# Seven sums of squares of an RMSNorm, folded by VectorE ahead of one ones-matmul each

**Profiler page.** One profiled execution on the slowest core, in us unless ns is written; L12 is line 12 of the kernel. 1 busy time (PEld: TensorE's weight loads), 2 busy tenths in 40 slices (PEclk: granted clock), 3 DMA queues, 4 the chain that ended last, 5 costly groups with the idle time before them and its releaser, 6 DMA issues.

```text
span 3168.5 us, 53809 instructions; the slowest of 8 cores (3163.7 to 3168.5 us)
## 1 busy us (share of the span) xinstructions
PE 3089.9 (98%) x18776; PEld 1688.8 (53%) x18776; DVE 1800.2 (57%) x2745; ACT 1167.6 (37%) x1742; POOL 517.3 (16%) x712
## 2 busy tenths in 40 slices
PE   6999999999999999999999999988999999999997
PEld 2554454555455545556777777754555445545553
DVE  3666666661576157615575656667663476438632
ACT  2343333440444044303454545554441444134411
POOL 0000000000000000003666666760000000000000
PEclk9999999999999999999999999999999999999998
DMA  9242231653455444443010010143535485344422
GB/s 197 105 124 101 75 116 51 114 125 86 93 131 125 90 95 126 119 109 112 12 32 15 20 26 18 27 112 75 90 77 133 104 125 149 101 107 125 107 50 90
DMA packets 64371, 292.32 MB, mean 92 GB/s; under 512 B 10224, under 2 KB 39792, under 8 KB 44528
## 3 DMA queue, kind: packets, MB, share of 16 engines
q0 software_dynamic: 16224, 124.26, 22.0%
q1 hardware_dynamic: 46592, 147.74, 14.4%
q10 hardware_dynamic: 1296, 16.88, 1.3%
HBM read 329.93 MB, written 81.63 MB: 130 GB/s over the span
## 4 chain that ended last, share of the span: by engine, by line
PE 93%; DVE 2%; DMA 2%; issue 1%; ACT 1%; POOL 0%; another core or an unknown queue 0%; DVEq 0%; ACTq 0%; POOLq 0%
PE bank L839 19%; PE bank L823 19%; PE bank L817 19%; PE bank L737 10%; PE bank L964 10%; PE bank L971 5%; PE bank L751 4%; PE bank L995 2%; PE bank L1021 2%; PE bank L911 2%; DMA A_wci<-conv_in 1%; PE bank L768 1%; DMA F_w<-ffn_up 1%; PE bank L698 0%; PE bank L713 0%
## 5 line engine op out<-in xcount | busy, mean ns | idle before, releaser
L817 PE MATMUL bank<-F_xn,F_w 128*128 128x458 bf16 (+2 forms) x3168 | 676.5, 357 | 4.0 <-DVE F_t L1485 2.1
L823 PE MATMUL bank<-F_xn,F_w 128*128 128x456 bf16 (+2 forms) x3168 | 676.0, 357 | 4.1 <-DVE F_a L1474 4.0
L839 PE MATMUL bank<-F_a,F_wd 128*128 128x456 bf16 (+2 forms) x3168 | 614.1, 355 | 0.0
L823 PEld LDWEIGHTS bank<-F_xn,F_w 128*128 128x128 bf16 x3168 | 309.1, 98 | 308.4 <-issue 9.5
L817 PEld LDWEIGHTS bank<-F_xn,F_w 128*128 128x128 bf16 x3168 | 309.9, 98 | 306.5 <-issue 7.3
L839 PEld LDWEIGHTS bank<-F_a,F_wd 128*128 128x128 bf16 x3168 | 308.7, 97 | 300.2
L1191 ACT ACTIVATE F_t<-F_t 128x456 f32<-128x456 f32 (+2 forms) x396 | 230.6, 582 | 641.5 <-DVE F_t L1485 641.3
L1474 DVE TENSOR_TENSOR F_a<-bank,F_t 128x456 bf16<-128x456 f32 (+2 forms) x396 | 250.2, 632 | 270.1 <-ACT F_t L1191 268.6
L1525 DVE TENSOR_TENSOR F_x<-bank,F_x 128x456 f32<-128x456 f32 x144 | 91.0, 632 | 487.2 <-PE bank L839 487.2
L964 PE MATMUL bank<-C_hn,C_w 128*128 128x512 bf16 x1536 | 360.7, 379 | 2.0 <-DVE C_kt L1581 2.0
L737 PE MATMUL bank<-A_xn,A_wci 128*128 128x458 bf16 (+2 forms) x1728 | 343.5, 358 | 4.1 <-DVE A_xn L1388 3.3
(11 more groups left out here) (99 smaller groups left out, 2291.3 us busy)
## 6 DMA issues: line engine op xcount, KB each, us to landing
F_w<-ffn_up POOLq DMA_DIRECT2D x66, 1024.0 KB, 9.9
F_wd<-ffn_down POOLq DMA_DIRECT2D x24, 1408.0 KB, 11.5
F_x<-x_d SPq DMA_DIRECT2D x15, 1832.0 KB, 11.9
x_d<-A_x ACTq DMA_DIRECT2D x9, 1832.0 KB, 5.8
x_d<-F_x SPq DMA_DIRECT2D x9, 1832.0 KB, 10.7
A_x<-x_tiles SPq DMA_DIRECT2D x8, 1832.0 KB, 11.4
x_d<-D_xs SPq DMA_DIRECT2D x6, 1832.0 KB, 6.5
out<-F_x SPq DMA_DIRECT2D x6, 1832.0 KB, 6.3
```

Of the source, the lines that this page charges most:

```text
L817: mm = e.matmul(bank[cu % 2][:, 0:n + 2], lhsT=w[:, c, q * 128:(q + 1) * 128], rhs=b["xn"][:, c, m0:m0 + n + 2], start=(c == 0), stop=(c = ...
L823: mm = e.matmul(bank[2 + cu % 2][:, 0:n], lhsT=w[:, c, (2 + q) * 128:(3 + q) * 128], rhs=b["xn"][:, c, 1 + m0:1 + m0 + n], start=(c == 0), ...
L839: mm = e.matmul(bank[DB[u % 3]][:, 0:n], lhsT=b["wd"][wn % 2][:, c, q * 128:(q + 1) * 128], rhs=b["a"][:, c, m0:m0 + n], start=(c == 0), s ...
```

**Old kernel.**

| what | us |
|---|---|
| time, median of 3 runs (range) | 3170.61 (3169.96 to 3170.61) |
| the profiled execution's own time | 3170.05 |
| span of its slowest core (all cores 3163.7 to 3168.5) | 3168.5 |
| TensorE matmul busy | 3089.9 (98%) |
| VectorE busy | 1800.2 (57%) |
| ScalarE busy | 1167.6 (37%) |
| TensorE's share of the chain that ended last | 93% |

**Computes.**

```python
def rmsnorm(x, w):
    xf = x.astype(jnp.float32)
    y = xf * lax.rsqrt(jnp.mean(xf * xf, axis=-1, keepdims=True) + EPS)
    return (y * w.astype(jnp.float32)).astype(x.dtype)

def conv_ffn(xn, w_up, conv_w, conv_b, w_down):
    g, u = jnp.split(xn @ w_up, 2, axis=-1)
    g = dwconv3(g, conv_w) + conv_b
    return (jax.nn.silu(g) * u) @ w_down

for i in range(DEPTH):          # DEPTH = 2, D_MODEL = 1024, SEQ = 4096, D_FF = 2816
    x = x + mixer_i(rmsnorm(x, norm_w[i, 0]))
    x = x + conv_ffn(rmsnorm(x, norm_w[i, 1]), ...)
return rmsnorm(x, final_norm)
```

**Modification.** Seven pieces are folded: in the first layer's FFN pieces 0 and 1 of macro tiles 0 and 1, in the second layer the attention tiles D4 and D7 and piece 0 of the last macro tile. VectorE makes six adds, in two chains by turns (in float32, in two free tiles of the up projection), and a seventh that adds the two chains and writes one bfloat16 chunk; TensorE makes one matmul with ones instead of eight. For the FFN pieces VectorE's adds stand behind the add of the first unit of the next piece. The one matmul of piece 0 stands a unit later than the eight did, that of piece 1 between the first gate group and the first up group of the next up projection. ScalarE squares piece 1 before it makes the root of piece 0. For D4 and D7 the adds stand behind unit 10, the matmul behind unit 12 (11 before), the norm behind unit 13 (12 before).

```diff
-        D_DN = {1: (6, 11, 12), 2: (16, 20, 21)}
+        D_DN = {1: (6, 12, 13), 2: (16, 20, 21)}
+        FOLD = ([("F", 0, 0), ("F", 0, 1), ("F", 1, 0), ("F", 1, 1)], [("D", 4), ("D", 7), ("F", 2, 0)])
+
+        def fold_squares(e, li, key):
...
+            t = [b["t"][2], b["t"][3]]
+            e.wait_ge(b["s_am"], 3 * FCH * ((mi if key[0] == "F" else i // 3 - 1) + 1))
+            for k, c in enumerate((4, 5, 2, 3, 6, 7)):
+                a = t[k % 2][:, 0:n]
+                if k0 + k >= 2:
+                    e.wait_ge(b["s_fo"], k0 + max(k - 1, 0))
+                e.tensor_tensor(out=a, in0=sq[:, c, 0:n], in1=sq[:, k, 0:n] if k < 2 else a, op=ALU.add).then_inc(b["s_fo"], 1)
+            e.wait_ge(b["s_fo"], k0 + 6)
+            e.tensor_tensor(out=sq[:, 0, 0:n], in0=t[0][:, 0:n], in1=t[1][:, 0:n], op=ALU.add).then_inc(b["s_fo"], 1)
...
@@ pe_F_stats (pe_D_stats alike)
+            if ("F", mi, j) in FOLD[li]:
+                e.wait_ge(b["s_fo"], 7 * FOLD[li].index(("F", mi, j)) + 7)
+                e.matmul(bank[7][:, 0:n], lhsT=ones[:, :], rhs=sq[:, 0, 0:n], start=True, stop=True).then_inc(b["s_st"], 1)
+                return
...
@@ pe_F
                         mm.then_inc(b["s_gp"], 1)
+                        if f == 0 and pi == 0 and mi and ("F", mi - 1, 1) in FOLD[li]:
+                            stats(mi - 1, 1)
...
-                        if og == 3 and j >= 1:
-                            stats(mi, j - 1)
+                            if og == 3 and 2 * j + q == (4 if ("F", mi, 0) in FOLD[li] else 3):
+                                stats(mi, 0)
+                            if og == 3 and 2 * j + q == 5 and ("F", mi, 1) not in FOLD[li]:
+                                stats(mi, 1)
...
@@ act_F
                 sq(mi, 0)
-                fin(mi, 0)
-                sq(mi, 1)
+                if ("F", mi, 0) in FOLD[li]:
+                    sq(mi, 1)
+                    fin(mi, 0)
+                else:
+                    fin(mi, 0)
+                    sq(mi, 1)
                 fin(mi, 1)
...
@@ dve_F
+                            if og == 3 and q == 0 and j and ("F", mi, j - 1) in FOLD[li]:
+                                fold_squares(e, li, ("F", mi, j - 1))
+                            if li == 1 and mi + 1 < NM and u - 24 * mi == 10:
+                                fold_squares(e, 1, ("D", 3 * mi + 4))
```

More of the change, by code:

```diff
@@ L169, in build_program @@
                       "wd0_in", "wd1_in", "sq0_out", "sq1_out", "sq2_out", "halo", "sq", "st", "ln", "rs", "nm",
-                      "gp", "up", "tp", "c1", "c2", "sl", "am", "dg", "ad"):
+                      "gp", "up", "tp", "c1", "c2", "sl", "am", "dg", "ad", "fo"):
                 b["s_" + n] = sem(f"F{li}_{n}")
@@ L231, in build_program @@
         D_UP = 36
-        D_DN = {1: (6, 11, 12), 2: (16, 20, 21)}
+        D_DN = {1: (6, 12, 13), 2: (16, 20, 21)}
+        FOLD = ([("F", 0, 0), ("F", 0, 1), ("F", 1, 0), ("F", 1, 1)], [("D", 4), ("D", 7), ("F", 2, 0)])
+        def fold_squares(e, li, key):
+            b = FB[li]
+            k0 = 7 * FOLD[li].index(key)
+            if key[0] == "F":
+                _, mi, j = key
+                n = f_pieces(m_sz[mi])[j][1]
+                sq = f_sq(li, mi, j)
+                e.wait_ge(b["s_sq"], 3 * mi + j + 1)
+            else:
+                i = key[1]
+                lo, hi = d_span(i)
+                n = hi - lo
+                sq = b["sq"][0]
+                e.wait_ge(d_sq, 4 * i + 4)
+            t = [b["t"][2], b["t"][3]]
[7 more added lines that the diff above has]
+            e.tensor_tensor(out=sq[:, 0, 0:n], in0=t[0][:, 0:n], in1=t[1][:, 0:n], op=ALU.add).then_inc(b["s_fo"], 1)
         C_hn = at(163808, "C_hn", [128, 2, KC, 2048], BF16)
@@ L927, in pe_D_stats @@
                     e.wait_ge(FB[1]["s_ln"], 3 * (i // 3 - 1))
+            if ("D", i) in FOLD[1]:
+                e.wait_ge(FB[1]["s_fo"], 7 * FOLD[1].index(("D", i)) + 7)
+                e.matmul(d_stat_bank(i)[:, a:n], lhsT=ones[:, :], rhs=FB[1]["sq"][0][:, 0, 0:n], start=True, stop=True).then_inc(d_st, 1)
+                return
             for c in range(KC):
```

**Outcome.** Change in run time: -0.25%.

| what | before | changed |
|---|---|---|
| median of the runs made side by side, us | 3170.43 | 3162.53 |
| changed / before, 95% interval | | 0.9975 (0.9967 to 0.9984) |
| span of the slowest core in the profiled execution, us | 3168.5 | 3159.6 |
| TensorE matmul busy, us (matmuls) | 3089.9 (18776) | 3081.1 (18727) |
| VectorE busy, us (instructions) | 1800.2 (2745) | 1825.6 (2794) |

The change gains 7.9 us, 0.25%. Forty-nine matmuls are gone and 49 adds have come. The median covers all executions; the ratio leaves the disturbed ones out.

What follows compares the result with a forecast made beforehand. TensorE, busy 98% of the span, was taken to bound the kernel where the change acts; 3.0 us at two boundaries plus 4.05 us gave 7.1 us, so 3163.5 us, range 3161.0 to 3167.0.

Steps and rivals of the forecast that it cites:

- Worth of a piece: Ones-matmuls on TensorE: seven fewer at 0.193 us each give 1.35 us a piece, 9.4 us for seven pieces.
- Worth of a boundary in the first layer: At each of two folded boundaries TensorE arrives 2.7 us earlier, ScalarE's chain about 1.2 us; about 1.5 us is kept.
- the wait before the third up group: At the first layer's folded boundaries, TensorE's 0.61 us wait for VectorE's gate, which hangs on ScalarE, grows to about 1.7 us.
- Length of a fold: On VectorE, seven adds at 0.632 us take 4.5 us with waits, slightly more than a unit of about 4.2 us.
- a margin of 0.4 us at the boundary: The second fold of a boundary ends on VectorE about 0.4 us before TensorE wants it.
- The way to the other side: Each chained add costs 1.0 us with its semaphore; a fold takes 7 us, two reach the boundary 4.3 us late; about 3172 us.
- The norm of an attention tile a unit later: At D4 and D7 the norm ends about 3 us later; VectorE waits 2 to 3 us for the next tile, inside two units' slack.
- Sum: 3.0 us from two first-layer boundaries plus 4.05 us from D4, D7 and the last piece: 7.1 us, so 3163.5 us.

**Why the prediction was right.**

The change makes the kernel 7.9 us faster, 3162.53 us against 3170.43 us (ratio 0.9975, 0.9967 to 0.9984), where 7.1 us and 3163.5 us were forecast. The main cause is that TensorE, the engine that sets the time, makes 49 ones-matmuls fewer. (A piece is up to 456 positions; its squares over 1024 channels were summed by eight matmuls with a matrix of ones, and in seven pieces VectorE now adds the eight chunks first and one matmul is left.) Shown: with the folds, the places and the order of the changed kernel but all eight matmuls made for each piece, the two attention tiles' stages took 120.79 and 120.77 us as before, against 119.43 and 119.41 us in the changed kernel, and the two boundaries of macro tiles in the first layer 1.07 and 1.13 us more than before.

- **Worth of a piece, 1.35 us.** It was forecast from seven matmuls at 1.54 / 8 = 0.193 us. Measured 1.36 us at both attention tiles, 1.47 us in the tail (median of cores that spread by 0.6 us). Right. The Trainium skill (TensorE: Matmul & The Clock Gate, "Wait — 56ns, not 53.3ns?") gives N / 2.4 GHz plus about 2.5 ns from start to start; an estimate from it for 456 columns is 192.5 ns. The trace agrees, 1.54 us for eight.
- **Worth of a boundary in the first layer, 1.5 us instead of 2.7.** Measured 1.64 and 1.58 us. Right, and with the mechanism forecast: the wait before the third up group was said to grow from 0.61 to about 1.7 us and grew to 1.67 and 1.73 us. It is ScalarE's chain (root of piece 1, copy, 3.2 us square of piece 2, table load, SiLU) and VectorE's gate behind it. With seven of the square's eight chunks left out it took 0.57 us, the wait fell to 0.19 us and each period, from one macro tile's down projection to the next's, by 1.48 us.
- **What piece 1's fold is worth there.** With the folds of piece 1 undone alone, a boundary still gained 1.16 and 1.34 us over before, and its wait was 0.61 us. So the fold of piece 1 brings 0.24 to 0.47 us of its 1.35 us, and 0.21 us of the larger figure is a second wait that came at one boundary only. The forecast lumped the two pieces and did not say that nearly all comes from piece 0.
- **Length of a fold, 4.5 us, and a margin of 0.4 us at the boundary.** Mis-sized. A fold takes 4.07 us (805.83 to 809.90), since adds that do not wait for their neighbour start every 0.54 us, not every 0.63. The second fold ends at 818.36, 1.06 us before its matmul starts at 819.42. The forecast multiplied the length of one add by seven. The error was on the safe side and touches no term of the sum.
- **The way to the other side, 1.0 us an add.** It did not happen. Each add waits for a semaphore of the add two before it, and that one had ended about 0.45 us earlier (two steps of 0.54 us less 0.63 us). Only the last add, which needs its direct neighbour, starts 0.10 us after that one's end.
- **The norm of an attention tile a unit later.** The load of the next tile was said to be issued about 3 us later and VectorE to wait 2 to 3 us, inside the slack of two units. Against the add of unit 10 it is issued 18.44 us behind (2448.05 - 2429.61) instead of 15.55 (2447.97 - 2432.42), 2.9 us later. The wait was mis-sized: 1.19 us on the slowest core, 0 to 2.5 us over the eight. TensorE does not wait at all, as forecast.
- **Sum.** Forecast 3.0 us for the two boundaries and 4.05 us for the three single pieces, 7.1 us; the stages give 1.64 + 1.58 + 1.36 + 1.36 + 1.47 = 7.4 us. A second comparison of the same kernels measured 7.5 us. What lies between 7.4 and the 7.9 us of the first comparison is not settled. It is inside that comparison's interval, and smaller than the waits for a late weight load (0 to 2.2 us on a core) that come and go in both kernels.

**What to carry to other kernels.**

When one engine is 98% busy and another idles beside it, a sum that the busy engine makes in eight steps can be folded by the idle one first; the worth is the removed steps, one by one, wherever the busy engine is what the next stage waits for. At a boundary between stages ask for each removed step which chain starts at its end: there a third engine's chain (root, copy, square, table load) took back 1.1 of 2.7 us, and what would have to be shortened is that chain. Undoing a single piece, and reading stage periods instead of whole times, tells effects of 0.3 us apart that a run time with a spread of 2 us cannot show.

**What the runs showed of the hardware.**

VectorE's adds of 456 columns are 0.63 us long each but start 0.54 us apart when the one before is not needed (four in 2.26 us), with two bfloat16 inputs and with one bfloat16 and one float32 alike. The Trainium skill (VectorE: DVE Perf Modes, "The TRN2 errata — SBUF-src ops pay a fixed extra latency per instruction") has (N + 151) / 0.96 for a float32 add; an estimate from it for 456 columns is 632 ns. The trace agrees for the length of one add (625 to 633 ns in the folds), and the step from one to the next is shorter.

In the tail the last eight ones-matmuls, behind an idle time of 4.85 us of TensorE, take 3.17 us instead of 1.70. First their line in the changed kernel and in the kernel before:

```profile
3143.96 3.17 PE L801 MATMUL bank<-F_sq,ones_sb 128*128 128x452 bf16 x8 [4.85 <-ACT F_sq L1198]
```

```profile
3152.83 3.17 PE L768 MATMUL bank<-F_sq,ones_sb 128*128 128x452 bf16 x8 [4.85 <-ACT F_sq L1157]
```

The table of windows of the changed kernel (window: its length, busy us and count of PE, PEld, DVE, ACT, POOL, then the granted clock, DMA share, GB/s), for the ones-matmuls of piece 1 and the first of piece 2:

```profile
3137.30:3139.00 1.70, 1.70 (x10) 0.69 (x8) 1.33 (x3) 0.00 (x0) 0.00 (x0) 1.00 0.00 0
3143.90:3145.50 1.60, 1.54 (x5) 0.66 (x6) 1.60 (x4) 0.00 (x0) 0.00 (x0) 0.50 1.04 440
```

The granted clock is 0.50, 1.2 GHz, where it was 1.00, 2.4 GHz, before the idle time. This piece was not folded, and before the change it took the same 3.17 us.
